# A decoder layer on eight cores: mixer steps inside dense steps, the PSUM copy on another engine, compression over full rows

### What does this kernel compute?

```python
x = x + 0.5 * swiglu(rmsnorm(x), w1, w3, w2)          # D_FF = 2816
h = rmsnorm(x)
x = x + hybrid_mixer(h, w_in, ...) @ w_out            # mLSTM, 4 heads x 128, and sparse attention, 8 heads x 64
x = x + 0.5 * swiglu(rmsnorm(x), w1, w3, w2)
out = rmsnorm(x)

def compress_blocks(x, pe, w1, b1, w2):               # x (B, T, 2, 64), for keys and for values
    idx = jnp.arange(127)[:, None] * 16 + jnp.arange(32)[None, :]
    blk = x[:, idx] + pe[:, None, :]
    flat = blk.transpose(0, 1, 3, 2, 4).reshape(B, 127, G, 32 * 64)
    return jax.nn.silu(flat @ w1 + b1) @ w2           # w1 (2048, 256)
```

### Which lines change?

The copy of the transposed tile from PSUM into `hT` is made by VectorE instead of ScalarE. In `spread`, a dense step of the kinds in `HALVED` appears twice in the plan, first with an "h" before it: TensorE does the first half of its matmuls there and the rest at the second place, and mixer steps may stand between. The compression lays two taps of 64 channels on the 128 rows: its input is loaded once as it is and once a token later, its weights are packed to match, and the number of matmuls halves, as does the number of casts of these weights (8 to 4).

```diff
+HALVED = ("u", "v", "y", "pf", "pt", "wo")
 def spread(dense, mixer):
...
     for st in dense:
-        out.append(st)
-        done += ROOM.get(st[0], 0.0) / total_d
-        while at < len(mixer) and sum_until(mixer, at) / total_m < done:
-            out.append(mixer[at][0])
-            at += 1
+        parts = (("h",) + st, st) if st[0] in HALVED else (st,)
+        for part in parts:
+            out.append(part)
+            done += ROOM.get(st[0], 0.0) / total_d / len(parts)
+            while at < len(mixer) and sum_until(mixer, at) / total_m < done:
+                out.append(mixer[at][0])
+                at += 1
...
-        cw1 = [ac.alloc(f"cw1_{i}", [128, 32, 256], BF16) for i in range(2)]
-        kvc = [ac.alloc(f"kvc{i}", [128, T], BF16) for i in range(2)]
+        cw1 = [ac.alloc(f"cw1_{i}", [128, 16, 256], BF16) for i in range(2)]
+        kvc = [ac.alloc(f"kvc{i}", [128, 2, T], BF16) for i in range(2)]
...
-        turns = [vs[4 * n] for n in range(11)] + [vs[88 + 44 * n // 29] for n in range(29)]
+        turns = [vs[6 * n] for n in range(7)] + [vs[88 + 44 * n // 29] for n in range(29)]
...
+            begun = {st[1:] for st in plan if st[0] == "h"}
             for st in plan:
+                early = st[0] == "h"
+                st = st[1:] if early else st
                 k = st[0]
+                full = 11 if k == "y" else 8
+                lo = full // 2 if st in begun and not early else 0
+                hi = full // 2 if early else full
                 if k in ("u", "v"):
...
-                    for q in range(8):
+                    for q in range(lo, hi):
                         ins = e.matmul(d[:, :], lhsT=w13[sl][:, 0 if k == "u" else 1, q, :], rhs=hT[:, q, h * 512:(h + 1) * 512],
                                        start=(q == 0), stop=(q == 7))
-                    ins.then_inc(*pe.inc("summed", st))
+                    if not early:
+                        ins.then_inc(*pe.inc("summed", st))
...
-                    for j in range(32):
-                        for g in range(2):
-                            r = slice(g * 64, g * 64 + 64)
-                            ins = e.matmul(pp[:, g, 0:127], lhsT=cw1[kv][r, j, hc * 128:(hc + 1) * 128], rhs=kvc[kv][r, j:j + 16 * 126 + 1:16],
-                                           start=(j == 0), stop=(j == 31))
+                    for g in range(2):
+                        for j in range(16):
+                            ins = e.matmul(pp[:, g, 0:127], lhsT=cw1[kv][:, j, hc * 128:(hc + 1) * 128],
+                                           rhs=kvc[kv][:, g, 2 * j:2 * j + 16 * 126 + 1:16], start=(j == 0), stop=(j == 15))
...
-                elif k in ("nt", "wt"):
...
-                    act.wait_ge("transposed", st)
-                    e.copy(out=hT[:, :, i * 128:(i + 1) * 128], in_=xp_b.rearrange("p (k t) -> p k t", k=8)).then_inc(*act.inc("hT_copied", st))
...
+                elif k in ("nt", "wt"):
...
+                    dve.wait_ge("transposed", st)
+                    e.tensor_copy(out=hT[:, :, i * 128:(i + 1) * 128], in_=xp_b.rearrange("p (k t) -> p k t", k=8)).then_inc(*dve.inc("hT_copied", st))
...
-                            e.dma_start(out=kvc[kv][:], in_=fm_d[s, 14 + kv]).then_inc(*sp.inc(f"kvc_in{kv}", s, 16))
+                            for g in range(2):
+                                rows = fm_d[s, 14 + kv, g * 64:(g + 1) * 64, :]
+                                e.dma_start(out=kvc[kv][0:64, g, :], in_=rows).then_inc(*sp.inc(f"kvc_in{kv}", (s, g, 0), 16))
+                                e.dma_start(out=kvc[kv][64:128, g, 0:T - 1], in_=rows[:, 1:T]
+                                            ).then_inc(*sp.inc(f"kvc_in{kv}", s if g else (s, g, 1), 16))
```

More of the change, by code:

```diff
@@ L365, in build_program @@
     wo_d = din("w_out", [128, 8, D])
-    cw1_d = din("cmp_w1", [2, 128, 32 * 256])
+    cw1_d = din("cmp_w1", [2, 128, 16 * 256])
     cw2_d = din("cmp_w2", [128, 2, 3 * 64])
-    pe_d = din("cmp_pe", [64, 2, 32])
+    pe_d = din("cmp_pe", [128, 2, 16])
     b1_d = din("cmp_b1", [128, 2, 2])
@@ L380, in build_program @@
     wob_d = scratch("wob", [128, 8, D])
-    cw1b_d = scratch("cw1b", [2, 128, 32 * 256])
+    cw1b_d = scratch("cw1b", [2, 128, 16 * 256])
     fm_d = scratch("fm", [nseq, 16, 128, T])
@@ L408, in build_program @@
         cw2 = ar.alloc("cw2", [128, 2, 192], BF16)
-        pe_t = ar.alloc("pe_t", [64, 2, 32], BF16)
+        pe_t = ar.alloc("pe_t", [128, 2, 16], BF16)
         b1_t = ar.alloc("b1_t", [128, 2, 2])
@@ L630, in hT_before @@
             return "summed", (("pt", s, b, st[-1], 2) if ff == 0 else ("v", 1, s, b, NF - 1, 1))
-        casts = [("cw1", kv, q) for kv in range(2) for q in range(4)] + [("w2", 0, q) for q in range(3)] + [("w13", f) for f in range(11)]
+        casts = [("cw1", kv, q) for kv in range(2) for q in range(2)] + [("w2", 0, q) for q in range(3)] + [("w13", f) for f in range(11)]
         casts += [("wo", q) for q in range(4)] + [("w2", 1, q) for q in range(3)] + [("w13", f) for f in range(11, NF)]
@@ L718, in build_program @@
         for kv in range(2):
-            later(pos[turns[4 * kv + 6]] + 2, "cw1", kv)
+            later(pos[turns[2 * kv + 3]] + 2, "cw1", kv)
         lp = [st for st in plan if st[0] == "pf"][-1]
@@ L765, in tensor_program @@
                     n, sl = wgt13(st)
[L766 to L769, removed]
-                    for q in range(8):
+                    d = dense[bank[st]] if lo else free_bank(st)
+                    if not lo:
+                        for i in range(4):
+                            pe.wait_ge(*hT_event(ff, s, b, 4 * h + i))
+                        pe.wait_ge(*w13_ready(n))
+                    for q in range(lo, hi):
                         ins = e.matmul(d[:, :], lhsT=w13[sl][:, 0 if k == "u" else 1, q, :], rhs=hT[:, q, h * 512:(h + 1) * 512],
                                        start=(q == 0), stop=(q == 7))
-                    ins.then_inc(*pe.inc("summed", st))
+                    if not early:
+                        ins.then_inc(*pe.inc("summed", st))
                 elif k == "y":
@@ L776, in tensor_program @@
                     n = w2_of["f", ff, s, b, fs]
[L777 to L781, removed]
+                    d = dense[bank[st]] if lo else free_bank(st)
+                    if not lo:
+                        pe.wait_ge("product", ("v", ff, s, b, 11 * fs + 10, i // 4))
+                        for q in range(3):
+                            pe.wait_ge(*w2_ready(n, q))
+                    for c in range(lo, hi):
                         ins = e.matmul(d[:, :], lhsT=aT[:, c, i * 128:(i + 1) * 128], rhs=w2[c // 4][:, c % 4, dh * 512:(dh + 1) * 512],
                                        start=(c == 0), stop=(c == 10))
-                    ins.then_inc(*pe.inc("summed", st))
+                    if not early:
+                        ins.then_inc(*pe.inc("summed", st))
                 elif k in ("nt", "wt"):
@@ L799, in tensor_program @@
                     n, sl = wgt13(st)
[L800 to L804, removed]
+                    d = dense[bank[st]] if lo else free_bank(st)
+                    if not lo:
+                        for i in range(4):
+                            pe.wait_ge("hT_copied", ("nt", 2, s, b, 4 * h + i))
+                        pe.wait_ge(*w13_ready(n))
+                    for q in range(lo, hi):
                         ins = e.matmul(d[:, :], lhsT=w13[sl][:, PAIR_OF[t][1], q, :], rhs=hT[:, q, h * 512:(h + 1) * 512],
                                        start=(q == 0), stop=(q == 7))
-                    ins.then_inc(*pe.inc("summed", st))
+                    if not early:
+                        ins.then_inc(*pe.inc("summed", st))
                 elif k == "pg":
@@ L826, in tensor_program @@
                     n = w2_of["p", s, b]
-                    d = free_bank(st)
-                    pe.wait_ge("hT_copied", ("nt", 2, s, b, i))
-                    pe.wait_ge(*w2_ready(n, q3))
+                    d = dense[bank[st]] if lo else free_bank(st)
+                    if not lo:
+                        pe.wait_ge("hT_copied", ("nt", 2, s, b, i))
+                        pe.wait_ge(*w2_ready(n, q3))
                     m = 280 if q3 == 2 else 512
-                    for q in range(8):
+                    for q in range(lo, hi):
                         ins = e.matmul(d[:, 0:m], lhsT=hT[:, q, i * 128:(i + 1) * 128], rhs=wtm[q3][:, q, :], start=(q == 0), stop=(q == 7))
-                    ins.then_inc(*pe.inc("summed", st))
+                    if not early:
+                        ins.then_inc(*pe.inc("summed", st))
                 elif k == "wo":
                     _, s, b, i, dh = st
-                    d = free_bank(st)
-                    pe.wait_ge("hT_copied", ("wt", s, b, i))
-                    for q in range(8):
+                    d = dense[bank[st]] if lo else free_bank(st)
+                    if not lo:
```

(22 more changed lines are left out.)

### What does the profiler show before the change?

One profiled execution on the slowest core, in us unless ns is written; L12 is line 12 of the kernel. 1 busy time (PEld: TensorE's weight loads), 2 busy tenths in 40 slices (PEclk: granted clock), 3 DMA queues, 4 the chain that ended last, 5 costly groups with the idle time before them and its releaser, 6 DMA issues.

```text
span 3220.7 us, 56612 instructions; the slowest of 8 cores (3174.8 to 3220.7 us)
## 1 busy us (share of the span) xinstructions
PE 2901.1 (90%) x17888; PEld 1373.1 (43%) x17888; DVE 1575.6 (49%) x3126; ACT 1297.9 (40%) x2337; POOL 574.2 (18%) x1146
## 2 busy tenths in 40 slices
PE   6998899999898889988798898979999888898998
PEld 3444444444444344444344443434444444444443
DVE  3336533562476564344664542666334554445434
ACT  3015511362243565444666521454344643445201
POOL 1001100110122333212221100232322321012000
PEclk9999999998899999999999997989999999999999
DMA  8787754552765546476353222783122422134211
GB/s 190 166 181 184 204 154 116 165 174 93 139 138 142 160 140 139 102 138 128 110 177 124 73 102 72 180 245 116 40 84 83 153 75 68 63 86 167 74 70 70
DMA packets 156808, 409.54 MB, mean 127 GB/s; under 512 B 19400, under 2 KB 75208, under 8 KB 149000
## 3 DMA queue, kind: packets, MB, share of 16 engines
q1 hardware_dynamic: 146808, 357.93, 37.2%
q0 software_dynamic: 9712, 47.99, 9.8%
HBM read 359.95 MB, written 117.49 MB: 148 GB/s over the span
## 4 chain that ended last, share of the span: by engine, by line
PE 73%; DVE 7%; ACT 6%; DMA 6%; issue 6%; SPq 2%; POOL 1%; DVEq 0%; ACTq 0%; POOLq 0%
PE dense L771 35%; PE dense L782 17%; PE dense L805 4%; ACT pt L1128 3%; PE aa L968 3%; PE dense L832 3%; PE pp L941 3%; PE dense L840 2%; PE pp L863 2%; PE xp L795 2%; PE pp L944 2%; DVE cacc L1202 1%; DVE nh L1189 1%; DMA out<-xs 1%; DMA mix<-msig 1%
## 5 line engine op out<-in xcount | busy, mean ns | idle before, releaser
L771 PE MATMUL dense<-hT,w 128*128 128x512 bf16 x5632 | 1305.9, 384 | 19.9 <-DMA w<-w13b 12.7
L771 PEld LDWEIGHTS dense<-hT,w 128*128 128x128 bf16 x5632 | 529.0, 99 | 641.6 <-issue 78.1
L1128 ACT ACTIVATE pt<-pp 128x1024 bf16<-128x1024 f32 (+4 forms) x576 | 477.5, 829 | 518.3 <-PE pp L941 270.7
L998 ACT ACTIVATE tt<-dense 128x512 f32<-128x512 f32 x352 | 210.1, 597 | 789.0 <-PE dense L771 788.0
L1143 DVE SCALAR_TENSOR_TENSOR tt<-tt,dense 128x512 f32<-128x512 f32 x352 | 241.1, 685 | 391.9 <-ACT tt L998 391.6
L1174 DVE SCALAR_TENSOR_TENSOR xs<-dense,xs 128x512 f32<-128x512 f32 x256 | 176.8, 691 | 353.9 <-PE dense L782 353.6
L1164 DVE TENSOR_TENSOR aT<-tt,dense 128x512 bf16<-128x512 f32 x352 | 242.1, 688 | 180.2 <-PE dense L771 168.6
L782 PE MATMUL dense<-w2a,aT 128*128 128x512 bf16 x1024 | 266.5, 383 | 0.1
L782 PE MATMUL dense<-w2b,aT 128*128 128x512 bf16 x1024 | 266.1, 383 | 0.0
L805 PE MATMUL dense<-hT,w 128*128 128x512 bf16 x1024 | 245.5, 391 | 15.9 <-ACT cacc L1032 12.2
L1359 DVE TENSOR_TENSOR pt<-pt,mask 128x1024 bf16<-128x1024 bf16 x224 | 143.9, 643 | 203.8 <-ACT pt L1128 200.8
(11 more groups left out here) (167 smaller groups left out, 2756.3 us busy)
## 6 DMA issues: line engine op xcount, KB each, us to landing
w<-w13b SPq DMA_DIRECT2D x154, 512.0 KB, 4.0
xs<-x SPq DMA_DIRECT2D x32, 512.0 KB, 5.5
w2b<-w2b SPq DMA_DIRECT2D x16, 1024.0 KB, 9.1
xm<-xs SPq DMA_DIRECT2D x32, 512.0 KB, 2.7
fm<-stage SPq DMA_DIRECT2D x128, 128.0 KB, 2.6
xs<-xm SPq DMA_DIRECT2D x32, 512.0 KB, 5.3
out<-xs SPq DMA_DIRECT2D x32, 512.0 KB, 3.2
w2a<-w2b SPq DMA_DIRECT2D x14, 1024.0 KB, 6.9
```

What stands on the lines that cost most here:

```text
L771: ins = e.matmul(d[:, :], lhsT=w13[sl][:, 0 if k == "u" else 1, q, :], rhs=hT[:, q, h * 512:(h + 1) * 512], start=(q == 0), stop=(q == 7))
L998: e.activation(out=t[:], in_=dense[bank[st]][:, :], func=AF.Tanh, scale=0.5).then_inc(*act.inc("tanhed", st))
L1128: e.activation(out=pt[n % 3][0:r, :, c0:c1], in_=pp[0:r, :, c0:c1], func=AF.Exp, scale=SC_N).then_inc(*act.inc("exped", st))
```

### How fast was the old version?

| | |
|---|---|
| time, median of 3 | 3221.25 us |
| profiled execution, its own time | 3222.24 us |
| span of its slowest core | 3220.7 us (others from 3174.8) |
| mean granted clock of TensorE on that core | 0.971 |
| TensorE matmuls busy | 2901.1 us, 90% |
| VectorE busy | 1575.6 us, 49% |
| ScalarE busy | 1297.9 us, 40% |
| GpSimd busy | 574.2 us, 18% |

### Did it help?

The kernel now needs 2.8% less time.

The changed kernel takes 3137.79 us (median of 4 runs, the lowest 3119.96) against 3221.71 us. The ratio is 0.9718, interval 0.9672 to 0.9764: it is 2.8% faster, by 76 to 106 us of 3221.71. Ratios in this document leave out executions in which one die ran at a lower clock than the other, in whatever kernel; the medians hold them, so kernels are compared by ratio, and where a profile was taken in such an execution, a core of the other die is shown.

The account below looks back on a forecast made before the run. TensorE was taken to bound the kernel, busy 2901 of 3221 us. Savings of 50 us (exponentials), 35 us (compression) and 12 us (clock), with nothing for the copy, gave 3221 - 50 - 35 - 12 = 3124 us, range 3070 to 3180.

Parts of the forecast that it names:

- the main term, 50 us for the exponentials: Score steps on TensorE: dense halves of about 0.9 us between them remove about half of 109 us waiting for ScalarE's exponentials.
- 35 us for the compression: Compression on TensorE: 256 products over 128 rows at the transposes' pace, about 23 us instead of 60.2 us.
- 12 us for the clock: After the eight compression steps: low clock loses 26 us of work, partly inside the step; half-length steps give 12 back.
- counted nothing either way: hT copies moved from ScalarE to VectorE: about 1.0 us each on either, exponentials sooner, normalised tiles later, net zero.
- normalised tiles, masks and products: Strongest slower case: VectorE takes the copy in front of these, every copy exposed, spreading gives nothing: about 3303 us.

### Why was the prediction right on the time and wrong on its terms?

The forecast was 3124 us, faster by 97 us; measured were 3137.79 us and a gain of 76 to 106 us. That the time agrees so well is luck: the main term, 50 us for the exponentials, was about 41 us too small, and the other two, 35 us for the compression and 12 us for the clock, rested on compression steps that would get shorter, and they did not. The errors nearly cancel.

- **Main cause.** The gain comes from the mixer's places in the middle of dense steps. The kernel before with this alone has a ratio of 0.9674 (interval 0.9628 to 0.9719), the whole change 0.9718 (0.9672 to 0.9764), and the copy and the compression without it 1.0016 (1.0001 to 1.0032). The forecast was that dense work would come between one score step and the next, and that is what happened. Scores of attention have one buffer pair, which the exponential on ScalarE must have read (1.02 us for 1024 elements) before the next scores are written. Where two score steps stood between the same two dense steps, TensorE waited. These waits went from 109.3 us to 18.2 us in the whole change, and to 27.1 us with the split alone.
- **The size of that term.** The step "I expect about half of those 109 us to go: 50 us" mis-sized it: 91 us went. The 109 us were 123 waits of 0.89 us on average, and half a dense step is 0.9 us, so that one half alone is about as long as the average wait. In places the distance is larger still: in one stretch of the trace the scores of one item are followed by half a dense step, the sums of another item (eight short matmuls) and another half before the next scores. Together that is 2.4 us from scores to scores, more than the 1.6 us from the start of the scores to the end of their exponential, and no wait is left there. In all, 43 of the 123 waits remain, 0.42 us each. The mechanism was right.
- **It is the place and not the longer plan.** With every dense step split in the plan, but mixer steps only behind second halves, the ratio to the kernel before was 1.0054 (1.0037 to 1.0072).
- **The compression.** The forecast said that 256 products over 128 rows would go at 80 to 90 ns, 35 us saved in all. This step failed: the group was 60.2 us before and 60.2 us after. The pace of the transposes was the wrong row to size it by, because the transposes read their moving operand contiguously and the compression reads every 16th element, 32 bytes apart. With the same products reading 127 neighbouring elements the group took 15.6 us, 61 ns each instead of 235. And the 118 ns of a product over 64 rows was no cost of one product: two ran side by side in the two halves of the rows, 235 ns for the pair. With the turns between the halves taken away the 512 products took 111.7 us, 218 ns each. Laying two taps on 128 rows gave up two products side by side for one over all rows, at the same strided pace. Two sections of the Trainium skill bear on this. "SBUF — State Buffer", the section "Door 1: The DMA port swizzle (why `[64,N]` ≈ `[32,N]`)", describes lines of 16 bytes in SBUF and says that an access which crosses to a new line "pays a penalty", with 8 bf16 elements as the step that is free; by that rule, a step of 16 bf16 elements pays on every column, and the 60.2 and 15.6 us agree. "TensorE: Matmul & The Clock Gate", the section "Part 3: Packing small matmuls — row/col tiling", says that small matmuls that lie in different tiles of the array run concurrently; the 111.7 against 60.2 us agree.
- **The clock.** The forecast gave 12 us back, because a compression step of half the length would lose less. The step wasn't shorter, so the term had no ground: behind a compression step the clock still falls to 0.50, which is 1.2 GHz. Over two stretches of 60 us with compression steps the mean was 0.83 and 0.77 after the change, and 1.00 in both with the contiguous operand. Those steps were shorter as well as contiguous, and which of the two kept the clock up was not separated. The forecast also counted low clock inside the step, and no loss is seen there: on one core four compression steps of the changed kernel took 7.53 us each, while the mean clock in them was 0.59, 0.81, 0.90 and 0.91. Some clock did come back, from another part of the change: the mean over the eight cores of the profiled execution was 0.975 before and 0.977 after, and 0.977 with the split alone, but 0.973 with copy and compression alone. As an estimate from these means and the spans (share missing from 1, times the mean span) this is 82 us before and 71 after, a size near the 12 us, but it came with the split and not with the compression.
- **The copy.** The forecast took 1.0 us for a copy on either engine and counted nothing either way. The balance was right, the duration wasn't: 684 ns on VectorE, 1009 ns on ScalarE. By the Trainium skill, "VectorE: DVE Perf Modes", the section "Why PSUM operands drop a tier", a PSUM operand caps an operation at the mode 2×_1P, and at 1× for float32; the trace agrees, as this copy of 1024 bf16 elements takes 684 ns, and VectorE's operations whose input from PSUM is 512 float32 elements take 684 to 689. The cheaper copy still brought nothing: TensorE's waits for it rose from 20.5 to 59.9 us, while waits for ScalarE's other work shrank by some 23. Of the 59.9 us, 24.3 came from four places where the copy stood behind a chain of small operations on 4 rows that keeps VectorE for about 6.3 us; the longest of these waits was 8.7 us. The forecast named normalised tiles, masks and products as VectorE's work in the way, and not this chain. With the copy on ScalarE TensorE waited at the same four places for 16.3 us, because ScalarE was held up by the same chain. With the copy back on ScalarE the ratio was 0.9689 (0.9575 to 0.9804), which can't be told from 0.9718.
- **What stays open.** The whole change is not measurably better than the split alone. TensorE's busy time in the profiles is 2896.8 us with the split alone and 2879.2 us with the whole; some matmul records can be missing, and the difference wasn't divided further. The small loss of copy and compression together (0.0001 to 0.0032 of the time) wasn't traced to either. Why the whole change with its mixer places back behind whole dense steps is 0.37% to 0.72% slower than the kernel before is open too.

### What carries over to other kernels?

When a bottleneck engine waits on a single buffer between short steps, put the long steps' own work between them, at a finer grain than whole steps: the distance in time from one use of the buffer to the next, against the reader's time, says how much of the wait will go. Before halving the number of matmuls, look at how the columns of the moving operand lie in memory and at whether the products over half the rows already run in pairs: busy time over count is not the cost of one product when two overlap. Take the pace for a new form from a row with the same access pattern, not only the same shape.

### What did the runs show of the hardware?

- A matmul of 127 columns over 128 rows took 235 ns with columns 32 bytes apart and 61 ns with neighbouring ones (60.2 and 15.6 us over 256).
- A compression step of 32 such strided matmuls took 7.53 us at every granted clock seen: the mean in four of these steps was 0.59, 0.81, 0.90 and 0.91.
- Products over 64 rows that alternate between the halves of the rows overlapped nearly fully: 512 took 60.2 us in turn and 111.7 us one half after the other.
- The granted clock fell from 2.4 to 1.2 GHz while TensorE showed no idle time, during and behind a series of strided matmuls, and in the same two stretches of compression it stayed at the upper level when the same number of matmuls read contiguously.
- A copy of 128x1024 bf16 from PSUM took 684 ns on VectorE and 1009 ns on ScalarE.
